# Splitting the mixer's pre-norm into two halves, placed beside the FFN's down projection and the first convolution matmuls

**Trace summary.** One profiled execution on the slowest core, in us unless ns is written; L12 is line 12 of the kernel. 1 busy time (PEld: TensorE's weight loads), 2 busy tenths in 40 slices (PEclk: granted clock), 3 DMA queues, 4 the chain that ended last, 5 costly groups with the idle time before them and its releaser, 6 DMA issues.

```text
span 7235.0 us, 100468 instructions; the slowest of 8 cores (7204.2 to 7235.0 us)
## 1 busy us (share of the span) xinstructions
PE 6246.7 (86%) x33154; PEld 2785.2 (38%) x33742; DVE 2654.1 (37%) x4150; ACT 2360.3 (33%) x4867; POOL 300.6 (4%) x313
## 2 busy tenths in 40 slices
PE   7996779999968888789999967999997788887997
PEld 3442334444423332334444423444443323232443
DVE  2135552332254343342332364423333434344223
ACT  2122132222245555522222212222222454554222
POOL 0000000000000000000000000000000000000000
PEclk7998999999978888899999988999998888888998
DMA  5442224454510000035445511355454000000454
GB/s 97 62 69 34 39 32 69 69 75 65 70 30 10 10 6 7 13 47 69 67 65 79 67 18 24 53 79 73 58 75 56 17 5 10 13 13 12 58 76 84
DMA packets 440918, 338.49 MB, mean 47 GB/s; under 512 B 5680, under 2 KB 431792, under 8 KB 440160
## 3 DMA queue, kind: packets, MB, share of 16 engines
q0 software_dynamic: 435152, 310.43, 31.2%
q1 hardware_dynamic: 5264, 21.60, 0.9%
HBM read 634.03 MB, written 8.39 MB: 89 GB/s over the span
## 4 chain that ended last, share of the span: by engine, by line
PE 78%; DVE 10%; issue 6%; ACT 5%; DMA 1%; DVEq 0%; ACTq 0%; SPq 0%; POOLq 0%
PE pb L243 63%; PE pb L691 5%; PE pb L695 4%; PE pb L670 3%; DVE MISC L281 2%; DVE RX L372 2%; PE pb L620 2%; PE pb L268 1%; ACT MISC L675 1%; DVE RX L532 1%; ACT MISC L263 1%; DVE RX L386 1%; DVE MISC L734 1%; DVE MISC L713 1%; ACT MISC L705 0%
## 5 line engine op out<-in xcount | busy, mean ns | idle before, releaser
L243 PE MATMUL pb<-RX,ring 128*128 128x512 bf16 (+1 forms) x16931 | 3190.9, 343 | 212.9 <-DVE RY L459 65.3
L243 PEld LDWEIGHTS pb<-RX,ring 128*128 128x128 bf16 x17280 | 1459.8, 99 | 1900.0 <-issue 407.3
L243 PE MATMUL pb<-RY,ring 128*128 128x512 bf16 (+1 forms) x8196 | 1525.5, 340 | 44.4 <-ACT RX L480 22.9
L459 DVE TENSOR_TENSOR RY<-MISC,pb 128x512 bf16<-128x512 f32 (+1 forms) x880 | 506.2, 582 | 1983.8 <-PE pb L243 1595.5
L456 ACT ACTIVATE MISC<-pb 128x512 f32<-128x512 f32 (+1 forms) x880 | 452.0, 514 | 1837.9 <-PE pb L243 1680.3
L243 PEld LDWEIGHTS pb<-RY,ring 128*128 128x128 bf16 x8320 | 703.1, 98 | 826.7 <-issue 67.5
L675 ACT ACTIVATE MISC<-pb 128x512 bf16<-128x512 f32 (+5 forms) x1440 | 672.6, 526 | 219.8 <-PE pb L670 198.2
L281 DVE RECIPROCAL MISC<-MISC 128x512 f32<-128x512 f32 (+1 forms) x120 | 327.5, 2729 | 1112.5 <-ACT MISC L278 1112.5
L691 PE MATMUL pb<-MISC,RY 128*128 128x512 bf16 (+5 forms) x1392 | 557.4, 405 | 132.1 <-DVE MISC L709 100.6
L695 PE MATMUL pb<-MISC,onesb 128*128 128x512 bf16 (+5 forms) x1408 | 569.7, 409 | 33.8 <-ACT MISC L675 28.4
L268 PE MATMUL pb<-MISC,onesb 128*128 128x512 bf16 (+1 forms) x925 | 316.2, 378 | 299.1 <-ACT MISC L263 272.7
(11 more groups left out here) (75 smaller groups left out, 2778.6 us busy)
## 6 DMA issues: line engine op xcount, KB each, us to landing
ring<-ffn_w_gu POOLq DMA_DIRECT2D x160, 1024.0 KB, 15.0
ring<-ffn_w_down POOLq DMA_DIRECT2D x64, 1408.0 KB, 12.7
ring<-ffn_w_gu POOLq DMA_DIRECT2D x32, 512.0 KB, 8.8
ring<-conv_w_in POOLq DMA_DIRECT2D x24, 512.0 KB, 9.1
ring<-attn_w_qkv POOLq DMA_DIRECT2D x24, 512.0 KB, 9.5
RY<-x SPq DMA_DIRECT2D x16, 512.0 KB, 9.3
out<-RY SPq DMA_DIRECT2D x16, 512.0 KB, 4.0
RX<-rope SPq DMA_DIRECT2D x2, 2064.0 KB, 8.3
```

The costliest lines, as they stand in the source:

```text
L243: ins = e.matmul(out_ps, l, rh, start=(i == 0), stop=(i == n - 1))
L459: P.op("dve", lambda e, sg=sg, up=up, n=n, j=j, off=off: e.tensor_tensor(out=act[:, j, off:off + n], in0=sg[:, 0:n], in1=up[:, 0:n], op=AL ...
```

**Timings so far.**

| | us |
|---|---|
| median of 3 runs (lowest to highest) | 7871.98 (7219.49 to 8017.74) |
| the profiled execution's own time | 7236.54 |
| its span (slowest core; cores 7204.2 to 7235.0) | 7235.0 |
| TensorE matmul busy | 6246.7 (86%) |
| VectorE busy | 2654.1 (37%) |
| ScalarE busy | 2360.3 (33%) |
| chain that ended last: TensorE, VectorE | 78%, 10% |
| of it VectorE L281 (reciprocal), L372 (post-norm), L532 (mixer's pre-norm) | 2.4%, 1.9%, 1.3% |

**Computes.**

```python
h = concatenate([meta, x], axis=1)            # 16 + 2048 rows of 1024
for i in range(DEPTH):                        # 4
    f = swiglu(rms_norm(h, ln_ffn1[i, 0]), ffn1_w_gu[i], ffn1_w_down[i])
    h = h + 0.5 * rms_norm(f, ln_ffn1[i, 1])
    hn = rms_norm(h, ln_mix[i, 0])            # the pre-norm in question
    if i % 2 == 0:
        m = short_conv_mixer(hn, conv_w_in[j], conv_w[j], conv_w_out[j])
    else:
        m = diff_attention_mixer(hn, attn_w_qkv[j], ...)
    h = h + rms_norm(m, ln_mix[i, 1])
    f = swiglu(rms_norm(h, ln_ffn2[i, 0]), ffn2_w_gu[i], ffn2_w_down[i])
    h = h + 0.5 * rms_norm(f, ln_ffn2[i, 1])
return h[:, N_META:]

def short_conv_mixer(h, w_in, conv_w, w_out):
    b, c, xt = split(h @ w_in, 3)
    u = c * xt
    u = causal_depthwise_conv(u, conv_w)      # width 3
    return (b * u) @ w_out
```

**Change tried.** The pre-norm of the mixer is split. Half A (tiles 0 to 2) is captured in the last pass of the FFN ahead and drained into its down projection, four operations after each matmul group, as is done for an FFN that follows. Half B (tiles 3 and 4) is issued in the mixer: in the attention mixer ahead of its first matmuls, after the deferred post-norm; in the convolution at the first pass's tile 3, with the deferred post-norm drained in portions of ten operations after the matmuls of tiles 0 to 2. The normalised activations lie in two buffers, read through `hnv`, and the convolution's matmuls use banks 0 to 5 where they used 0 to 2 and 4 to 6.

```diff
@@ -196,7 +196,16 @@
 
         hn_st = RXb[:, 0:KC * STW].rearrange("p (k c) -> p k c", k=KC)
         f_st = RXb[:, KC * STW:3 * KC * STW].bitcast(F32).rearrange("p (k c) -> p k c", k=KC)
-        hn_all = RXb[:, 0:KC * NT].rearrange("p (k c) -> p k c", k=KC)
+        hn_B = RXb[:, KC * STW:KC * STW + KC * 1024].rearrange("p (k c) -> p k c", k=KC)
+
+        def hnv(c0, n):
+            if c0 < STW:
+                assert c0 + n <= STW
+                return hn_st[:, :, c0:c0 + n]
+            return hn_B[:, :, c0 - STW:c0 - STW + n]
+
+        def hnkey(t):
+            return ("hn", t) if t < 3 else ("hnm", t)
         rope_sb = RXb[:, KC * NT:KC * NT + 4 * NT].bitcast(F32).rearrange("p (a c) -> p a c", a=2)
         act = RYb.rearrange("p (j c) -> p j c", j=JC)
         y_all = RYb[:, 0:KC * NT].rearrange("p (k c) -> p k c", k=KC)
@@ -464,6 +473,8 @@
             drain(micro_post)
             if nxt is not None and nxt[0] == "ffn":
                 ffn_pre(nxt, True)
+            elif nxt is not None and nxt[0] == "mix":
+                pre_norm_mixer_A(8 + 2 * nxt[1], True)
             fi = 0
             first_f = {t: True for t in S}
             for m0 in range(0, KC, 2):
@@ -523,21 +534,35 @@
 
         all_tiles = [(t, TILES[t][0]) for t in range(5)]
 
-        def pre_norm_mixer(vpre):
-            for (t, off) in all_tiles:
+        def pre_norm_mixer_A(vpre, lazy):
+            fn = lambda: pre_norm(locs(SUPERS[0]), hn_st, vpre, HNK + HNK_MIX)
+            if lazy:
+                capture(micro_pre, fn)
+            else:
+                fn()
+            sched["pre_done"] = ("mixA", vpre)
+
+        def pre_norm_mixer_B(vpre):
+            for t in SUPERS[1]:
                 c0, n = TILES[t]
                 rs = rstd[t % 2]
                 norm_stats(h[:, :, c0:c0 + n], n, rs, [hkey(t)], D * NORM_EPS, bank=6)
                 for k in range(KC):
                     P.op("dve", lambda e, k=k, c0=c0, n=n, rs=rs: e.scalar_tensor_tensor(
-                        out=hn_all[:, k, c0:c0 + n], in0=h[:, k, c0:c0 + n], scalar=gvec(vpre, k),
+                        out=hnv(c0, n)[:, k, :], in0=h[:, k, c0:c0 + n], scalar=gvec(vpre, k),
                         in1=rs[:, 0:n], op0=ALU.mult, op1=ALU.mult),
-                        r=[hkey(t), ("rstd", id(rs)), "GT"], w=[("hnm", t)], war=(HNK + FSK if k == 0 else ()))
+                        r=[hkey(t), ("rstd", id(rs)), "GT"], w=[("hnm", t)], war=(FSK + HNK_MIX + ["rope"] if k == 0 else ()))
+
+        def mixer_pre(vpre):
+            if sched["pre_done"] != ("mixA", vpre):
+                flush_deferred()
+                pre_norm_mixer_A(vpre, False)
+            drain(micro_pre)
 
         def conv_mixer(j, vpre, vpost, nxt):
             win = cin_d[j]
-            flush_deferred()
-            pre_norm_mixer(vpre)
+            mixer_pre(vpre)
+            pend_B = [True]
             P.op("dve", lambda e: e.memset(u_buf[:, 0:2], 0.0), w=["u0"], war=RYK)
             cw = lambda tap, m: GT[:, m, 24 + 3 * j + tap:24 + 3 * j + tap + 1]
             gi = 0
@@ -550,12 +575,18 @@
                     m = m0 + ml
                     for (t, c0) in all_tiles:
                         n = TILES[t][1]
-                        pbs = [4 * (gi % 2), 4 * (gi % 2) + 1, 4 * (gi % 2) + 2]
+                        if t == 3 and pend_B[0]:
+                            drain(micro_post)
+                            pre_norm_mixer_B(vpre)
+                            pend_B[0] = False
+                        pbs = [3 * (gi % 2), 3 * (gi % 2) + 1, 3 * (gi % 2) + 2]
                         gi += 1
                         for sec in range(3):
                             mm_group(banks[pbs[sec]][:, 0:n],
-                                     [(wv[sec][:, k, ml * 128:(ml + 1) * 128], hn_all[:, k, c0:c0 + n]) for k in range(KC)],
-                                     r=[("ring", s), ("hnm", t)], w=[("pb", pbs[sec])])
+                                     [(wv[sec][:, k, ml * 128:(ml + 1) * 128], hnv(c0, n)[:, k, :]) for k in range(KC)],
+                                     r=[("ring", s), hnkey(t)], w=[("pb", pbs[sec])])
+                        if pend_B[0]:
+                            drain(micro_post, 10)
                         bp, cp, xp = (banks[q] for q in pbs)
                         xs = sgt[gi % 2]
                         P.op("act", lambda e, xs=xs, xp=xp, n=n: e.activation(out=xs[:, 0:n], in_=xp[:, 0:n], func=AF.Copy),
@@ -603,8 +635,8 @@
                         for sec in range(2):
                             pb = 2 * par + sec
                             mm_group(banks[pb][:, 0:n],
-                                     [(wv[sec][:, k, hl * 128:(hl + 1) * 128], hn_all[:, k, c0:c0 + n]) for k in range(KC)],
-                                     r=[("ring", s), ("hnm", t)], w=[("pb", pb)])
+                                     [(wv[sec][:, k, hl * 128:(hl + 1) * 128], hnv(c0, n)[:, k, :]) for k in range(KC)],
+                                     r=[("ring", s), hnkey(t)], w=[("pb", pb)])
                             tb = (tq, tk)[sec][par]
                             P.op("act", lambda e, pb=pb, n=n, tb=tb: e.activation(out=tb[:, 0:n], in_=banks[pb][:, 0:n],
                                                                                   func=AF.Copy),
@@ -641,8 +673,8 @@
                         for ii, kt in enumerate(kts):
                             kc0, kn = KT[kt]
                             mm_group(banks[pb][0:kn, ii * 128:(ii + 1) * 128],
-                                     [(hn_all[:, k, kc0:kc0 + kn], wv[2][:, k, hl * 128:(hl + 1) * 128]) for k in range(KC)],
-                                     r=[("ring", s)] + HNK_MIX, w=[("pb", pb)])
+                                     [(hnv(kc0, kn)[:, k, :], wv[2][:, k, hl * 128:(hl + 1) * 128]) for k in range(KC)],
+                                     r=[("ring", s)] + [hnkey(t_) for t_ in ALLT], w=[("pb", pb)])
                         for ii, kt in enumerate(kts):
                             kn = KT[kt][1]
                             P.op("act", lambda e, pb=pb, ii=ii, kt=kt, kn=kn: e.activation(
```

**Predicted.** VectorE was taken to set the end at the four FFN-to-mixer boundaries. Gains of 2 x 21 and 2 x 16 less 4 x 7.5 gave 44 us against 7236.5 us: 7192 us predicted, range 7140 to 7228 us.

**Effect.** New time over old: 0.9908, so faster.

The changed kernel is faster: the ratio of its executions to those of the kernel before is 0.9908, with a 95% interval of 0.9865 to 0.9952, so 0.9% less (0.5% to 1.4%). The medians of all 14 executions each, 7662.08 us after and 7351.29 us before, say nothing on the change: in many executions of either kernel the four cores of one die, or all eight, ran at a lower granted TensorE clock, and the ratio leaves those out. The best executions took 7157.34 to 7159.63 us after and 7214.97 to 7219.49 us before. The profiled execution of the changed kernel took 7574.84 us, with a mean clock of 0.857 and spans around 7560 us on cores 0 to 3, and 0.920 and 7150.4 to 7155.9 us on cores 4 to 7.

The account below looks back on a forecast made before the run.

Parts of the forecast that it names:

- The main cause: Where an FFN ends and a mixer begins (four places): VectorE sets the end; 23 us of its pre-norm work leave this stretch.
- Attention: From FFN end to attention mixer: 23 us of VectorE work moved out less 7 us, a gain of 16 us each.
- 7 us of remainder and delay: At the mixer's start: 14 captured operations stay behind, some 10 us, of which 3 fit into the wait before the first reciprocal.
- Convolution: Behind the FFN: tiles 0 to 2 also run beside the post-norm; first pass to about 79 us from 100, gain 21 us.
- Price in the down projection: Down projection ahead of each mixer: carrying the statistics of two tiles costs about 7 us more, say 7.5 us.
- The sum: Whole kernel: 2 x 21 + 2 x 16 - 4 x 7.5 = 44 us gained, against 7236.5 us.
- the first term of the sum, the time before: Whole kernel before the change: 7236.5 us, from the profiled execution, against which the 44 us were set.

**Why the prediction came out as it did.**

**The main cause was as forecast.** The forecast was that VectorE, not TensorE, sets the end where an FFN hands over to a mixer, and that moving the pre-norm of tiles 0 to 2 (half A) into the down projection shortens its chain there. So it was: from the last down-projection matmul to the attention mixer's first matmul it was 80.3 us and is 63.9 us, and to the convolution's second pass 106.0 and is 83.7 us. Two more reciprocals (6.7 us) in the part that stayed in this stretch lengthened it by 6.4 to 6.9 us at all four places; the same two in the part that was moved lengthened it by 2.1 us at most (at one convolution, about 0.5 us or less elsewhere) and the kernel not at all. With half A put first in the mixer, in place of the down projection, attention took 80.2 us again.

**Attention: a gain of 16 us each forecast, 16.4 and 16.4 measured.** The arithmetic by VectorE's rows held: 23 us moved, 7 us of remainder and delay.

**Convolution: 21 us each forecast, 22.3 and 19.9 measured.** The first pass was followed to 79 us behind the FFN and ended at 79.5. The share of the overlap is small: with the deferred post-norm and the rest of the pre-norm (half B) put ahead of the convolution's first matmuls, the second pass starts only 4.4 and 3.0 us later. Most of the gain is half A here too.

**Price in the down projection: 7.5 us each forecast, 6.5 measured** (76.1 to 82.6 us). The term was taken from the first FFN pass, with three tiles and its own first waits. A nearer row was there: in the kernel before, the same 78 operations run in the same 16 slots ahead of every FFN that follows an FFN, and such a down projection took 82.6 us (3527.8 to 3610.4 us on core 4) where the one ahead of a mixer took 76.1. Of the 6.5 us, 1.8 are the way in which the operations fall into portions of four: with two more VectorE operations ahead of tile 2 the down projection took 80.8 us, and a wait of 1.41 us at tile 2's first statistics matmul was gone.

**The banks: nothing forecast, 3.4 us at each convolution measured** with that edit alone in the kernel before. The diff's new bank numbers were read as neutral, since there are two sets either way; that the output projection starts in bank 4, and which read frees bank 4 last, was not followed through the code.

**The sum.** Forecast 2 x 21 + 2 x 16 - 4 x 7.5 = 44 us. Measured on core 4: 22.3 + 19.9 + 16.4 + 16.4 - 4 x 6.5 = 49 us, and 6 us behind the convolutions, 55 us. The best executions differ by 58 us (7215.0 to 7157.3). So of the missing 14 us, 4 are the price, 6 the banks and 1 the boundaries; about 3 lie in places that the change leaves alone (2.2 of them, on core 4, in the first FFN's down projection) and stay open. The convolution's two misses, 1.3 too little and 1.1 too much, cancel by luck. As a ratio the forecast, 7192 / 7236.5 = 0.994, lies in the measured interval, 0.987 to 0.995, close to its upper end: the gain was forecast somewhat too small.

**The step that failed is the first term of the sum, the time before.** The forecast was a gain of 44 us taken from 7236.5 us, the one profiled execution: 7192 us, with 7140 to 7228, for an execution like that one. The table of before had shown a median of 7871.98 us beside a lowest of 7219.49, and no term of the sum and no part of the range stood for that. In 14 executions the kernel before took 7215 to 8126 us and the changed one 7157 to 8087, the long ones with a lower granted clock on one die or both. The changed kernel's median of 7662.08 us is outside the range, and so is its own profiled execution, 7574.84 us. Why some executions get the lower clock stays open: no run here shows it.

Against the best executions, 7157 to 7160 us, which lie in the range but some 35 us under 7192, the same term is off by 21 us: the profiled execution of before took 7236.5 us where the best took 7215. Its slowest core, core 6, needed 256.9 us for its first gate and up stage, core 4 only 230.4; from 90 to 240 us the granted clock of core 6 was 0.81, core 4's 0.99:

```profile
90.00:240.00 150.00, 148.66 (x800) 66.00 (x814) 24.81 (x51) 23.44 (x51) 7.00 (x8) 0.81 0.39 50
```

```profile
90.00:240.00 150.00, 150.00 (x989) 72.39 (x988) 30.34 (x61) 28.34 (x62) 8.34 (x9) 0.99 0.41 54
```

The columns are the window, its length, busy time and count of TensorE, its weight loads, VectorE, ScalarE and GpSimd, the granted clock, and DMA. In the same 150 us core 6 (first line) did 800 matmuls and core 4 did 989. That has nothing to do with the change, and it was in the profile that the sum was set against. The other 14 us are the gain, forecast at 44 and measured at 58, as told above.

**What to carry to other kernels.**

Work that is moved off an engine's serial chain into a stretch where that engine idles gives back its own duration, less what the other engines must now carry; size that price by the nearest place where the kernel already does the same thing, not by the first one in the trace. When VectorE is the bound, overlap of TensorE work with it gives little (here 3 to 4 us at a convolution) as long as that work brings VectorE operations of its own into the chain: what has to be looked for is which operations free the next tile (whether to put those first would pay was not tried here). Where operations are drained in fixed portions, see that a matmul and the squares it needs do not fall into the same portion, and when bank numbers change, look which read frees the bank that the next stage starts in. A time that is forecast as an absolute number needs a range for how the executions of the kernel before differ among themselves; a gain does not.

**What the runs showed of the hardware.**

A 512-column reciprocal costs VectorE 3.35 us in every run, against 6.74 us for eight products of the same tile, 0.8 us each: one reciprocal is worth four products. The Trainium skill, "VectorE: DVE Perf Modes", section "First, the fixed hardware budget", says that the reciprocal is an iterative divide with a repeat count of 8; the trace agrees that it is slow, with a factor of 4.

TensorE pays for the hole in front of it a second time. The granted clock was 1.00 (2.4 GHz) from 591 to 597 us, where tile 2's 24 matmuls took 5.34 us. In the 42 us that followed, TensorE had only 24 matmuls of statistics to do while VectorE worked; when it came back it was at 0.50, the lower level (1.2 GHz), and tile 3's 24 matmuls took 7.86 us. Nor was a long hole ahead of it each time: tile 1's 24 matmuls, which began at 582.41 us behind 24 matmuls of 16 columns and nine of statistics with short waits between them, also ran at 0.50 in their first 2.6 us and took 7.31 us. The windows of the changed kernel, columns as above:

```profile
591.00:597.00 6.00, 5.32 (x25) 2.38 (x25) 4.83 (x6) 2.64 (x5) 0.00 (x0) 1.00 0.00 0
639.00:643.00 4.00, 3.71 (x9) 1.31 (x10) 3.90 (x3) 0.00 (x0) 0.00 (x0) 0.50 0.00 0
643.00:647.00 4.00, 4.00 (x16) 1.55 (x14) 3.48 (x6) 0.00 (x0) 0.00 (x0) 0.82 0.01 2
```

The 0.81 of core 6 before, over 150 us of dense matmuls, is something else. Core 7 had 0.81 there as well, cores 4 and 5 of the same die 0.99 and 1.00, and the four cores of the other die 0.98 to 1.00. The Trainium skill, "TensorE: Matmul & The Clock Gate", section "Seeing it yourself", tells of a peak-current limit of 13/16 of the clock (0.8125) for a whole die on which three or more cores run dense matmuls. The size agrees with this trace; that it takes the whole die, and always, does not: here it took two of four busy cores. What sets it off in one execution and not in the next, no run here shows.
